# A hybrid decoder layer on eight cores: loading and turning x, the seam between two sequences, and the layout of the weights

**Trace summary.** One profiled execution on the slowest core, in us unless ns is written; L12 is line 12 of the kernel. 1 busy time (PEld: TensorE's weight loads), 2 busy tenths in 40 slices (PEclk: granted clock), 3 DMA queues, 4 the chain that ended last, 5 costly groups with the idle time before them and its releaser, 6 DMA issues.

```text
span 2582.7 us, 48500 instructions; the slowest of 8 cores (2571.9 to 2582.7 us)
## 1 busy us (share of the span) xinstructions
PE 2346.7 (91%) x15776; PEld 1181.5 (46%) x15776; DVE 1239.3 (48%) x2664; ACT 1164.2 (45%) x1914; POOL 800.6 (31%) x1443
## 2 busy tenths in 40 slices
PE   0988889988999999999979887998989999999998
PEld 0455455555444444444435444555554444444443
DVE  0845553346578322221785555525455872222237
ACT  2258879877423210011424787997771231101112
POOL 1124443343224400010741444434331352001118
PEclk9999999999999999999989998999999999999999
DMA  9910122621545641061974102216116357301603
GB/s 236 117 20 8 20 34 29 90 25 22 107 50 104 121 63 25 9 83 20 246 144 70 20 13 31 33 27 85 24 24 117 37 119 110 41 9 20 83 17 123
DMA packets 296513, 166.26 MB, mean 64 GB/s; under 512 B 208080, under 2 KB 281040, under 8 KB 295760
## 3 DMA queue, kind: packets, MB, share of 16 engines
q0 software_dynamic: 175376, 74.33, 25.1%
q1 hardware_dynamic: 120896, 88.83, 13.7%
HBM read 191.83 MB, written 16.78 MB: 81 GB/s over the span
## 4 chain that ended last, share of the span: by engine, by line
PE 74%; DVE 11%; issue 4%; DMA 4%; ACT 3%; POOL 1%; DVEq 0%; SPq 0%; POOLq 0%; ACTq 0%
PE ps L1658 12%; PE ps L1633 11%; PE ps L1638 11%; PE ps L874 7%; PE ps L581 7%; PE ps L937 4%; PE ps L1209 4%; PE ps L898 3%; PE ps L1224 3%; PE ps L1539 3%; PE ps L1191 2%; PE ps L929 2%; PE ps L1397 2%; PE ps L1405 2%; DMA xf<-x 1%
## 5 line engine op out<-in xcount | busy, mean ns | idle before, releaser
L967 ACT ACTIVATE PT<-ps 128x512 bf16<-128x512 f32 (+1 forms) x912 | 475.6, 607 | 109.5 <-PE ps L874 103.0
L1668 ACT ACTIVATE sgt<-ps 128x512 bf16<-128x512 f32 x176 | 105.0, 597 | 655.5 <-PE ps L1633 655.5
L1633 PE MATMUL ps<-h1T,wgub 128*128 128x512 bf16 x1408 | 334.7, 381 | 15.2 <-DMA h1T<-hbf 11.2
L1688 DVE TENSOR_TENSOR AT<-ps,sgt 128x512 bf16<-128x512 f32 x176 | 121.7, 691 | 458.7 <-PE ps L1638 455.0
L1638 PE MATMUL ps<-h1T,wgub 128*128 128x512 bf16 x1408 | 333.6, 380 | 0.0
L1254 ACT ACTIVATE DT<-ps 128x1024 bf16<-128x1024 f32 (+1 forms) x288 | 267.2, 978 | 84.2 <-PE ps L1191 84.2
L1658 PE MATMUL ps<-WDN,AT 128*128 128x512 bf16 x1408 | 304.5, 379 | 0.0
L995 POOL TENSOR_SCALAR_AFFINE_SELECT PT<-PT 128x128 bf16<-128x128 bf16 x512 | 148.9, 314 | 307.5 <-ACT PT L967 306.3
L1633 PEld LDWEIGHTS ps<-h1T,wgub 128*128 128x128 bf16 x1408 | 137.7, 98 | 183.9 <-issue 20.1
L581 PE MATMUL ps<-xT,wbuf 128*128 128x512 bf16 x640 | 144.9, 388 | 81.6 <-SPq L574 72.3
L1612 POOL DMA_DIRECT2D wgub<-wgu x44 | 39.0, 887 | 571.4 <-PE ps L1638 544.8
(11 more groups left out here) (180 smaller groups left out, 3196.5 us busy)
## 6 DMA issues: line engine op xcount, KB each, us to landing
wgub<-wgu POOLq DMA_DIRECT2D x44, 512.0 KB, 5.6
xf<-x SPq DMA_DIRECT2D x32, 512.0 KB, 5.3
z2acc<-x SPq DMA_DIRECT2D x32, 512.0 KB, 11.7
out<-z2acc SPq DMA_DIRECT2D x32, 512.0 KB, 2.7
mwbuf<-wgm POOLq DMA_DIRECT2D x48, 256.0 KB, 5.2
WDN<-wdn POOLq DMA_DIRECT2D x44, 256.0 KB, 14.5
wbuf<-wn POOLq DMA_DIRECT2D x20, 256.0 KB, 9.6
dwbuf<-wd POOLq DMA_DIRECT2D x20, 256.0 KB, 4.4
```

Source lines behind the costliest of these rows:

```text
L967: act.activation(out=PT[n % NPT][:, 512 * i:512 * i + w], in_=pb(bank)[:, 0:w], func=AF.Exp, scale=0.125).then_inc(*tick("nexp", (s, n, i)))
L1633: mm = pe.matmul(pb(b), lhsT=wgub[j % 3][:, k, 0:128], rhs=h1T[:, k, cs], start=k == 0, stop=k == 7)
```

**Timings so far.**

| | before |
|---|---|
| time, median of 3 runs | 2588.13 us |
| the profiled execution's own time | 2584.2 us |
| its span (slowest core) | 2582.7 us |
| TensorE busy (PE) | 2346.7 us, 91% |
| VectorE, ScalarE, GpSimd busy | 1239.3, 1164.2, 800.6 us |
| granted clock of the cores | 0.978 to 0.982 |
| DMA queue of software descriptors (weights) | 74.33 MB, 25.1% of 16 engines |
| DMA queue of hardware descriptors (x, tables, output) | 88.83 MB, 13.7% |

**Task.**

```python
def hybrid_mixer(x, w_in, ...):
    proj = x @ w_in                                  # x: (16, 2048, 1024)
    (q_nsa, k_c, v_c, k_s, v_s, k_w, v_w, g_nsa, q_df, k_df, v_df, g_merge) = jnp.split(proj, split_at, axis=-1)
    q_rot = rope_partial(q_nsa, pos)
    k_cmp = compress_blocks(k_c, ...); v_cmp = compress_blocks(v_c, ...)
    o_cmp, probs = compressed_attention(q_nsa, k_cmp, v_cmp)
    idx = select_blocks(probs, S)
    o_slc = selected_attention(q_rot, rope_partial(k_s, pos), v_s, idx)
    o_win = window_attention(q_rot, rope_partial(k_w, pos), v_w)
    y_a = gates[0] * o_cmp + gates[1] * o_slc + gates[2] * o_win
    y_b = diff_attention(rope_partial(q_df, pos), rope_partial(k_df, pos), v_df, diff_lambda, ...)
    return (gm[0] * (y_a @ w_branch_a) + gm[1] * (y_b @ w_branch_b)) @ w_o

h = layer_norm(ALPHA * x + hybrid_mixer(x))
out = layer_norm(ALPHA * h + (silu(h @ w_gate) * (h @ w_up)) @ w_down)
```

**Modification.** For the first sequence, all 16 tiles of x are loaded at once into sixteen buffers (in regions that stage np fills later), cast in groups of four, transposed by TensorE into banks 4 to 7 and copied to xT by VectorE; stage x is gone. The first 16 units are then taken by token group (c, c, k, k for each group, in banks 0 to 3), and the other 24 by tile. In both sequences the order of tiles becomes c, k, r, q, and the copies of the rotated rows of k go out ahead of those of q. The stage end of ff between the two sequences is replaced by single waits. The lambda sums move from the start to the end of stage np. The weights wn, wd, wgm, wo and wgu are laid out on the host so that each partition's share of a tile is one run of 4 KB or more, and the largest DMA element is 4096 bytes instead of 2048.

```diff
+def _by_tile(w, n):
+    return np.ascontiguousarray(w.reshape(128, 8, -1, n).transpose(2, 0, 1, 3).reshape(-1, 128, 8 * n))
...
-    out["wn"] = _kmajor(w_in[:, cols])
+    out["wn"] = _by_tile(_kmajor(w_in[:, cols]), 128)
...
-    "npp": "proj projV cmp1 cmp2", "nap": "nqk npv selT",
+    "npp": "proj projV cmp1 cmp2 xpose", "nap": "nqk npv selT",
...
-    "npv": "un_v nrot hb x2 gT", "nav": "nsm cev wev sev nsel maskv ybf",
+    "npv": "un_v nrot hb x2 gT xkeep", "nav": "nsm cev wev sev nsel maskv ybf",
...
-UNITS = [(kind, j, tg) for kind, j in [("r", 0), ("r", 1), ("c", 0), ("c", 1)] + [("q", j) for j in range(4)]
-         + [("k", 0), ("k", 1)] for tg in range(4)]
+TILES = [("c", 0), ("c", 1), ("k", 0), ("k", 1), ("r", 1), ("r", 0)] + [("q", j) for j in range(4)]
+WN_TILE = [2, 3, 8, 9, 1, 0, 4, 5, 6, 7]
+
+def units_of(s):
+    first = [(u, tg) for tg in range(4) for u in range(4)] if s == 0 else [(u, tg) for u in range(4) for tg in range(4)]
+    return [(*TILES[u], tg, u) for u, tg in first + [(u, tg) for u in range(4, 10) for tg in range(4)]]
...
+    xs = []
+    for lo, hi in ((33.75, 49.75), (66, 90), (98, 122)):
+        region("xs", lo, hi)
+        xs += [place("xs", f"xs{len(xs) + i}", [128, DM], F32) for i in range(int(hi - lo) // 4)]
...
+    def x_tile(s, tt):
+        return (xs[tt], f"xs{tt}") if s == 0 else (xf[tt % 3], f"xf{tt % 3}")
+
     def x_load(s, tt):
-        if tt >= 3:
+        to, landed = x_tile(s, tt)
+        if s and tt >= 3:
             sp.wait_ge(*at("xb", (s, tt - 3)))
-        sp.dma_start(out=xf[tt % 3][:], in_=x_rows(s, tt)).then_inc(*land(f"xf{tt % 3}", (s, tt)))
+        sp.dma_start(out=to[:], in_=x_rows(s, tt)).then_inc(*land(landed, (s, tt)))
...
+    def pe_turn_x(tt):
+        pe.wait_ge(*at("xb", (0, tt)))
+        for k in range(8):
+            mm = pe.transpose(out=pbf(4 + tt % 4)[:, k * 128:(k + 1) * 128], in_=xb[tt % 4][:, k * 128:(k + 1) * 128],
+                              identity=ident[:])
+        mm.then_inc(*tick("xpose", (0, tt)))
+
+    def dve_keep_x(tt):
+        dve.wait_ge(*at("xpose", (0, tt)))
+        dve.tensor_copy(out=xT[:, :, tt * 128:(tt + 1) * 128], in_=pbf(4 + tt % 4).rearrange("p (k t) -> p k t", k=8)).then_inc(
+            *tick("xkeep", (0, tt)))
...
-    def pe_x(s):
-        end_stage(pe, "pe", s, "x")
...
     def np_weights(s, u):
         if u >= 4:
-            pool.wait_ge(*at("proj", (s, 4 * (u - 4) + 3)))
-        pool.dma_start(out=wbuf[u % 4][:], in_=D["wn"][:, :, u * 128:(u + 1) * 128],
-                       max_dma_last_dim=2048).then_inc(*land(f"wbuf{u % 4}", (s, u)))
+            pool.wait_ge(*at("proj", (s, max(n for n, x in enumerate(units_of(s)) if x[3] == u - 4))))
+        pool.dma_start(out=wbuf[u % 4][:], in_=D["wn"][WN_TILE[u]].rearrange("p (k c) -> p k c", k=8),
+                       max_dma_last_dim=4096).then_inc(*land(f"wbuf{u % 4}", (s, u)))
...
+    def np_bank(s, n):
+        return n % 4 if s == 0 and n < 16 else n % 8
+
     def pe_np(s):
+        units = units_of(s)
         for n in range(40):
-            kind, j, tg = UNITS[n]
+            kind, j, tg, u = units[n]
+            if s == 0 and n < 16 and n % 4 == 0:
+                for tt in range(n, n + 4):
+                    if tt >= 4:
+                        pe.wait_ge(*at("xkeep", (s, tt - 4)))
+                    pe_turn_x(tt)
+                for tt in range(n, n + 4):
+                    pe.wait_ge(*at("xkeep", (s, tt)))
...
+            if s and n < 8:
+                pe.wait_ge(*at("z2", (s - 1, 1, 12 + n // 2)))
+            before = n - 4 if s == 0 and (n < 16 or n < 24 and n % 8 < 4) else None if s == 0 and n < 24 else n - 8
+            if before is not None and before >= 0:
+                for who in FREED[units[before][0]]:
+                    pe.wait_ge(*at(who, (s, before)))
+            proj(np_bank(s, n), wbuf[u % 4], tg).then_inc(*tick("proj", (s, n)))
...
+    def stored(eng, s, tt):
+        for t_ in (tt - 1, tt):
+            eng.wait_ge(*at(f"out{t_ % 2}", (s, t_)))
...
     def act_np(s):
+        if s == 0:
+            for tt in range(4):
+                x_cast(s, tt)
+        else:
+            stored(act, s - 1, 9)
         for n in range(40):
-            kind, j, tg = UNITS[n]
+            kind, j, tg, u = units_of(s)[n]
+            if s == 0 and n < 12 and n % 4 == 0:
+                for tt in range(n + 4, n + 8):
+                    x_cast(s, tt)
+            if s and n == 24:
+                act.wait_ge(*at("lnh", (s - 1, "ff", NTT - 1)))
...
     def dve_np(s):
+        if s:
+            stored(dve, s - 1, 9)
+            dve.wait_ge(*at("xb", (s, NTT - 1)))
         for g in range(2):
             dve.memset(KW[g][64:96, :], 0.0)
...
+            if s == 0 and n < 16 and n % 4 == 0:
+                for tt in range(n, n + 4):
+                    dve_keep_x(tt)
+            if n == 16:
+                if s:
+                    stored(dve, s - 1, NTT - 1)
+                for h in range(8):
+                    dve.memset(Tq[h][64:96, 0:512], 0.0)
+                for it in range(4):
+                    dve.memset(xh[it][:], 0.0)
+                dve.wait_ge(*at("ropec", s))
+                dve.wait_ge(*at("ropes", s))
...
     def pool_np(s):
+        if s == 0:
+            for u in range(4):
+                np_weights(s, u)
+        else:
+            stored(pool, s - 1, 10)
+            pool.wait_ge(*at("dn", (s - 1, 1, NTT - 1)))
+            pool.wait_ge(*at("xb", (s, NTT - 1)))
...
+        if s == 0:
+            pool.wait_ge(*at("xb", (s, 3)))
         for it in range(2):
-            pool.dma_start(out=w1h[it][:], in_=D["w1"][it], max_dma_last_dim=2048).then_inc(*land(f"w1h{it}", s))
+            pool.dma_start(out=w1h[it][:], in_=D["w1"][it], max_dma_last_dim=4096).then_inc(*land(f"w1h{it}", s))
...
     def sp_np(s):
+        if s == 0:
+            for tt in range(NTT):
+                x_load(s, tt)
...
     def ff_weights(s, j):
...
-        pool.dma_start(out=wgub[j % 3][:], in_=D["wgu"][:, :, j * 256:(j + 1) * 256],
-                       max_dma_last_dim=2048).then_inc(*land(f"wgub{j % 3}", (s, j)))
+        pool.dma_start(out=wgub[j % 3][:], in_=D["wgu"][j].rearrange("p (k c) -> p k c", k=8),
+                       max_dma_last_dim=4096).then_inc(*land(f"wgub{j % 3}", (s, j)))
...
-        end_stage(pe, "pe", s, "ff")
+        if s + 1 == NSEQ:
+            end_stage(pe, "pe", s, "ff")
```

More of the change, by code:

```diff
@@ L62, in prep_shared @@
         cols += list(range(OFF[name], OFF[name] + 512))
-    out["wd"] = _kmajor(w_in[:, cols])
+    out["wd"] = _by_tile(_kmajor(w_in[:, cols]), 128)
     out["wdv"] = _kmajor(w_in[:, OFF["v_df"]:OFF["v_df"] + 512])
-    out["wgm"] = _kmajor(w_in[:, OFF["g_m"]:OFF["g_m"] + 2048])
+    out["wgm"] = _by_tile(_kmajor(w_in[:, OFF["g_m"]:OFF["g_m"] + 2048]), 128)
     out["wa"] = _kmajor(np.asarray(inp["w_branch_a"], np.float32)[0])
     out["wb"] = _kmajor(np.asarray(inp["w_branch_b"], np.float32)[0])
-    out["wo"] = _kmajor(np.asarray(inp["w_o"], np.float32)[0])
+    out["wo"] = _by_tile(_kmajor(np.asarray(inp["w_o"], np.float32)[0]), 512)
     wgu = np.asarray(inp["w_gate_up"], np.float32)[0]
@@ L72, in prep_shared @@
     gu = np.concatenate([g, u], axis=2).reshape(DM, NHC * 256)
-    out["wgu"] = _kmajor(gu)
+    out["wgu"] = _by_tile(_kmajor(gu), 256)
     out["wdn"] = _kmajor(np.asarray(inp["w_down"], np.float32)[0])
@@ L583, in proj @@
         return mm
+    def x_tile(s, tt):
+        return (xs[tt], f"xs{tt}") if s == 0 else (xf[tt % 3], f"xf{tt % 3}")
     def x_load(s, tt):
-        if tt >= 3:
+        to, landed = x_tile(s, tt)
+        if s and tt >= 3:
             sp.wait_ge(*at("xb", (s, tt - 3)))
-        sp.dma_start(out=xf[tt % 3][:], in_=x_rows(s, tt)).then_inc(*land(f"xf{tt % 3}", (s, tt)))
+        sp.dma_start(out=to[:], in_=x_rows(s, tt)).then_inc(*land(landed, (s, tt)))
     def x_cast(s, tt):
-        act.wait_ge(*at(f"xf{tt % 3}", (s, tt)))
+        got, landed = x_tile(s, tt)
+        act.wait_ge(*at(landed, (s, tt)))
         if tt >= 4:
-            act.wait_ge(*at(f"xT{tt % 4}", (s, tt - 4)))
-        act.copy(out=xb[tt % 4][:], in_=xf[tt % 3][:]).then_inc(*tick("xb", (s, tt)))
+            act.wait_ge(*(at(f"xT{tt % 4}", (s, tt - 4)) if s else at("xpose", (s, tt - 4))))
+        act.copy(out=xb[tt % 4][:], in_=got[:]).then_inc(*tick("xb", (s, tt)))
+    def pe_turn_x(tt):
[8 more added lines that the diff above has]
+            *tick("xkeep", (0, tt)))
     def x_turn(s, tt):
@@ L642, in rotate @@
         dve.tensor_tensor(out=to[:, cs], in0=a_[:], in1=b_[:], op=ALU.add).then_inc(*tick(done, (s, n)))
+    def np_bank(s, n):
+        return n % 4 if s == 0 and n < 16 else n % 8
     def pe_np(s):
+        units = units_of(s)
         for n in range(40):
-            kind, j, tg = UNITS[n]
+            kind, j, tg, u = units[n]
[6 more added lines that the diff above has]
+                    pe.wait_ge(*at("xkeep", (s, tt)))
```

(111 more changed lines are left out.)

70 lines of the change are left out of this document (20 added, 50 removed).

**After the run.** The edit saved 1.6% of the run time.

The changed kernel takes 2545.64 us (median of 4 runs, 2544.16 to 2546.28) against 2588.06: a ratio of 0.9838, with a 95% interval of 0.9824 to 0.9851, so 42 us faster. The forecast was 2550, in 2534 to 2567.

The account below looks back on a forecast made before the run. TensorE, busy 91% of the span, was taken to bound the kernel, with gains where it idles: 20 us in the first sequence, 15 in the second, 3 from weights, 38 in all, so 2550 us, range 2534 to 2567.

Parts of the forecast that it names:

- the start: First sequence, up to the compression: its four chains end near 124 instead of 144 us, 20 us gained.
- the seam between the sequences: Second sequence's projections: TensorE starts 13 us earlier, runs out of banks near 1317 us, ends near 1384 against 1399: 15 gained.
- the layout: Weight loads: 4 KB runs shorten transfers that TensorE seldom waits for, 3 us gained.
- TensorE begins near 20 us: First sequence: 4 MB of reads, four x and four weight tiles, take some 17 us at 233 GB/s.
- A token group takes 13 us: First sequence, four groups: evacuations 5.5 us, projections 6.9, last copy 0.7; the sixteen units end near 72 us.
- From the seventeenth unit on VectorE is the limit: First sequence: memsets 5 us, rotations 22, q copies 22, giving 122 us, where the compression needs its last bank.
- The slower side: First sequence: sixteen queued x loads delay weights, groups take 20 us, similar second-start waits; about 2600 us; over 2% slower: 0.02.

**Why the prediction was right.**

The time fell inside the forecast range, 42 us under the kernel before. The main cause is the new start of the first sequence, in which all of x is loaded at once, TensorE turns it, and projections begin by token group at 19.59 us instead of 58.88. With that start alone undone, the changed kernel takes 2554.4 us instead of 2535.9 (median core of cores 4 to 7), so it is worth 18.5 us. It needs its parts together. With only the turning given back to DMA the kernel takes 2559.3 us instead of 2537.3 (cores 0 to 3), and the compression starts as late as with the whole start undone. With only the order by token group undone it takes 2547.1. These two were run on another chip than the changed kernel, which can account for some 4 us of each.

The rest can be told as steps from the kernel before to the changed one, all for the median core of cores 4 to 7: 2577.1 us before; 2563.6 with the new weight layout alone, 13.5 less; 2554.4 with the single waits between the sequences, the new order of tiles and the later lambda sums added, 9.2 less; 2535.9 with the new start, 18.5 less. Of the 9.2 us, putting back the stage end between the sequences alone costs 7.7.

The forecast was a sum of three terms, 20 us for the start, 15 for the seam between the sequences and 3 for the layout. By place, the median core gained 28 us up to the first attention (163.1 to 134.9), 4 at the seam and 9 elsewhere (7.5 in the merge stage). The 28 contain 2.6 us that the layout gives there by itself, and some 3 that go with loads of x issued at 1.1 us instead of 6.6, once the sync engine no longer waited for the lambda sums first. That the total came out within 4 us is in part luck: the seam was forecast 11 us too high, the start and the layout together 14 too low.

- *TensorE begins near 20 us, since 4 MB must arrive at 233 GB/s.* It began at 19.59 us. This held.
- *A token group takes 13 us, 5.5 of them four copies of 1024 columns by VectorE.* It took 10.7 us. Four copies took 2.48 us and a single one 0.69: the price had been doubled from a 512-column row in float32, while a transpose leaves bfloat16. The Trainium skill, page "PSUM — Partial Sum Buffer", section "Specifications (TRN2)", gives VectorE 0.52 ns per element where it moves 2-byte elements two at a time, against 1.04. The trace agrees in the ratio, 1024 bfloat16 columns in the 0.69 us of 512 float32 ones. Over four groups the miss is 9 us.
- *From the seventeenth unit on VectorE is the limit: memsets, rotations, q copies, 50 us.* It held: from 61.92 us to the end of the last q copy at 112.65 it is 50.7 us. The forecast then had the four compression chains end 2 us behind that copy. They ended 4.9 us behind it, at 117.55 instead of the forecast 124, where the kernel before had 144.2.
- *At the seam TensorE starts at once and ends 15 us earlier.* The first half held: the 13.4 us of idle time are gone. The second failed: the median core kept 3.6 us. The forecast had TensorE run out of banks until VectorE had caught up. It did, for 2.2 us, but then the fifth weight tile was missing, for 17.22 us on the slowest core and 3.9 to 15.1 on the others. Against a kernel with the stage end put back, TensorE's start was 14 us earlier and GpSimd's issue of the tile only 4: it came 12 us behind GpSimd's last work of the layer norm, after four position loads and two compression weights, and took 26.8 us to landing. With two tiles issued ahead of those, the landing took 5.8 us, the slowest core's 17.22 us went, its stretch from the first unit to the compression took 79.4 instead of 92.2 us, and the median core of cores 4 to 7 gained 6.1 us in the whole. A load that was never waited for had been hidden by the stage end. Even then the seam gains 10 us (79.6 against 89.7), not 15; what takes the other 5 wasn't traced.
- *Shorter weight transfers bring 3 us, since TensorE seldom waits for them.* The largest miss in proportion: 13.5 us. About 9 of them are in the merge stage of the second sequence (67.7 to 58.7 us on the median of cores 4 to 7), where TensorE waited once for a gate weight tile, 2.6 to 11.0 us on cores 4 to 7, and then ran at half clock for a while. TensorE is the path there, so the stage was longer by the wait and by 1.7 to 2.6 us more. The Trainium skill, page "DMA: Bandwidth & Descriptors", section "Specifications", asks for at least 512 bytes for line rate. The trace agrees: around that stage on core 5, weight packets of 256 bytes took 45 ns each, those of 2048 bytes 203, so 0.18 against 0.10 ns a byte.
- *The slower side, that sixteen queued loads hold up the weights and stretch the groups to 20 us,* didn't come. The loads took 20.7 us to landing in the median, but a group needed only its own four.

**What to carry to other kernels.**

Where an early start is taken out of a barrier, look at what every other engine has in its queue between there and the first thing that the moved engine will need: a load that was on time against the old start can be late against the new one. At a cold start count the DMA engines' packets, not only the bytes, and try to give a transpose to an engine that idles: sixteen turns by DMA cost as much DMA time as loading the same tiles. A wait of the bounding engine for a DMA was worth more than its length in the merge stage, but the two waits of 4 us at the seam cost nothing, because VectorE ended last behind them. So price a change of layout by adding up those rows, and ask for each what ends last behind it.

**What was not expected of the hardware.**

- A turn of a 128 x 1024 bfloat16 tile on TensorE, eight transposes, took 0.49 us (32 in 1.95 us), and VectorE's copy of it 0.62 to 0.69 us. With the old start put back, the same turns by DMA were 1024 packets of 256 bytes a tile, 22 ns each, so 353 us of DMA time for sixteen tiles.
- Four position loads of 4 KB each, made of 4-byte elements, are 4096 packets. In the 10 us from 1294 us on core 5 such packets took 122 us, of 207 us that the times of all its packets add up to, ahead of the weight tile in the queue.
- During the wait for that tile the granted clock fell. TensorE did nothing from 1305.4 us on, and the clock was 0.50, the level of 1.2 GHz, throughout 1310 to 1320 us and 0.60 on average in 1320 to 1330. The first two units behind the wait took 3.37 and 2.72 us, the others 1.73. So TensorE lost 2.6 us on top of the 17.2, though the stage as a whole was only 12.8 us longer than with the tile in time.
